# Sixteen bias copies, two first tiles projected together, and block forward substitution in an 8-core hybrid encoder kernel

### What is the reference?

```python
def group_bias(rel_bias_g, dil, half):              # layer A: T5 relative bias, one row of 384 per head
    rel = (kk - W - qq) * dil
    return transpose(rel_bias_g[t5_bucket(rel)], (2, 0, 1))

def dilated_attention_mixer(h, w_in, w_out, rel_bias):
    proj = h @ w_in
    ...                                             # per group: softmax(q k^T * scale + bias) v, with lse
    return (softmax_mix(outs, lses) * silu(z)) @ w_out

def chunk_gated_delta(q, k, v, beta, g):            # layer B, per head and direction
    A = where(strict, einsum('cd,sd->cs', kb, kc) * decay, 0.0)
    sol = triangular_solve(A, rhs, lower=True, unit_diagonal=True)
    ...                                             # then a scan over the chunks, with a state per direction
```

### Which lines change?

The bias rows are copied 16 times, not 128 times, straight from SBUF (one DMA a group), and the skewed tiles are read back by 24 DMAs of 16 partitions. Each group's bias has its own semaphore, and DVE waits for it ahead of the first softmax step of that group. The constants that only layer B uses, and the two weight tiles, are loaded behind x; tiles 2 and 3 ahead of the bias. The spread `rstd` stays in PSUM (banks 6, 7), DVE reads it there in halves of 512 columns. `project_two` projects tiles 0 and 1 together, the second into `ps_s`.

For the inverse, `low` keeps its blocks below the diagonal blocks: POOL zeroes the four 32x32 diagonal blocks (`low_cut`, four memsets of 32x384) in place of the two multiplications by masks. With M = D·low (`carry`) the inverse is built as D + M(D + M(D + M·D)): three products of one matmul a unit (`first_rows`, `second_rows`, `last_rows`). DVE adds after each, into `part_inv`, which takes the place of `low1`.

```diff
-            for j in range(2):
-                load_w(j, j, j)
             load_x(xT, 0, KD)
+            for j in range(2):
+                load_w(j, j, j)
+            for dst, src in late_consts:
+                sp.dma_start(dst, src).then_inc(late_loaded, 16)
             sp.wait_ge(rows_copied, NG + 1)
-            sp.dma_start(bias_rows.ap().rearrange("(g h) r -> h g r", g=NG), rows[:, :, :]).then_inc(rows_stored, 16)
-            sp.wait_ge(rows_stored, 16)
-            sp.dma_start(bias_copies.ap(), bass.AP(bias_rows, 0, [[REL, NG * HEADS], [0, P], [1, REL]])).then_inc(rows_copied_out, 16)
-            sp.wait_ge(rows_copied_out, 16)
+            for g in range(NG):
+                sp.dma_start(bias_copies.ap()[g], rows[:, g, :].unsqueeze(1).broadcast_to([HEADS, SKEW, REL])).then_inc(rows_copied_out, 16)
...
+                for g in (1, 0):
+                    for p in range(0, P, SKEW):
+                        sp.dma_start(bias01[g][p:p + SKEW, :, :],
+                                     skewed(g, REL0 - BAND - p, 4 * BAND)).then_inc(bias_loaded[g], 16)
...
             def sequence():
+                load_w(2, 2, 0)
+                load_w(3, 3, 1)
                 load_bias()
...
+            def project_two():
+                for k in range(KD + 1):
+                    if k < KD:
+                        ...
+                        lo_ready(k, 0)
+                        rank_k(ps_proj, 0, k)
+                    if k:
+                        rank_k(ps_s, 1, k - 1)
...
-            project_first(0, 0)
-            project(0, 0, 48, 72)
+            project_two()
+            project(0, 0, 96, 24)
             pe.wait_ge(v_padded, 1)
             first_scores(0, 0, 2)
...
                 for k in range(KD):
-                    dve.scalar_tensor_tensor(out=x_sb[:, k, :], in0=x_sb[:, k, :], scalar=..., in1=rstd, ...)
+                    for n in range(2):
+                        dve.wait_ge(rstd_spread, m * 2 + (n + 1))
+                        mv = dve.scalar_tensor_tensor(out=x_sb[:, k, half], in0=x_sb[:, k, half], scalar=..., in1=ps_rstd[n][:, :], ...)
...
 # POOL, front(h)
-                pool.tensor_tensor(low1, low, masks[:, 1:2, :].broadcast_to([P, NU, P]), ALU.mult).then_inc(low1_done, 1)
                 pool.wait_ge(blocks_stored, h * 64 + 64)
-                pool.tensor_tensor(low, low, masks[:, 2:3, :].broadcast_to([P, NU, P]), ALU.mult).then_inc(low2_done, 1)
+                for b in range(NB):
+                    r = slice(BLK * b, BLK * b + BLK)
+                    pool.memset(low[r, :, r], 0.0).then_inc(low_cut, 1)
...
 # DVE, head(h): part_inv = inv + psum, for the first and the second product
+                def add_rows(g, made, base, out):
+                    dve.wait_ge(made, G0 + (g + 1))
+                    dve.tensor_tensor(part_inv[:, u, :], inv[:, u, :], psum[base + g % 2]..., ALU.add).then_inc(out, 1)
                 for g in range(UNIT_GROUPS):
-                    (two adds: inv_t += psum[4 + g % 2]; inv += psum[6 + g % 2])
+                    add_rows(g, first_made, 4, first_out)
                     ...
+                for g in range(2):
+                    add_rows(g, second_made, 6, second_out)
                 if more:
                     convolve(h + 1, 2, 0, 2)
                 for g in range(UNIT_GROUPS):
                     ...
+                    if g == 0:
+                        add_rows(2, second_made, 6, second_out)
...
 # ACT, head(h): one take_group round fewer (x2 is gone), take_keys(h + 1, 1) stands alone
```

More of the change, by code:

```diff
@@ L44 @@
 REL0 = 191
+SKEW = 16
 NUM_BUCKETS = 32
@@ L266, in program @@
         sumsq = take(S)
-        rstd = take(S)
+        used[0] += S
         x1_own = take(KD, OWN)
@@ L727, in project_first @@
                 for k in range(KD):
[L728 to L738, removed]
+                    lo_ready(k, m)
+                    gate_products(k)
+                    rank_k(ps_proj, 0, k)
             def gate_products(k):
@@ L867, in head, with carry @@
                     mm.then_inc(inv_turned, 1)
-                def first_x(g):
+                def carry(g):
                     pe.wait_ge(inv_t_out, G0 + (g + 1))
                     if g > 1:
[L873 to L898, removed]
+                        pe.wait_ge(carry_out, G0 + (g - 1))
                     for j in range(4):
@@ L1108, in scale @@
                                           [P, NC // 2, P]), ALU.mult).then_inc(rstd_diagonal, 1)
[L1109 removed]
                 for k in range(KD):
[L1111 to L1113 removed]
+                    for n in range(2):
+                        dve.wait_ge(rstd_spread, m * 2 + (n + 1))
+                        half = slice(HALF * n, HALF * n + HALF)
+                        mv = dve.scalar_tensor_tensor(out=x_sb[:, k, half], in0=x_sb[:, k, half],
+                                                      scalar=normw[:, layer, k:k + 1], in1=ps_rstd[n][:, :],
+                                                      op0=ALU.mult, op1=ALU.mult)
+                    mv.then_inc(h_scaled, 1)
                     if k % 2:
@@ L1684, in rms @@
                                scale=1.0 / D, bias=eps_c[:, :]).then_inc(rms_done, 1)
-                for n in range(2):
-                    act.wait_ge(rstd_spread, m * 2 + (n + 1))
-                    act.activation(rstd[:, HALF * n:HALF * n + HALF], ps_proj[n][:, :],
-                                   ACT.Copy).then_inc(rstd_out, 1)
             def split_h(m):
@@ L1937, in head @@
                     square_q(h + 1)
-                act.wait_ge(vw_made, h * UNIT_GROUPS + UNIT_GROUPS)
-                for g in range(UNIT_GROUPS):
-                    take_group(g, x2_made, 2, xm, x2_out)
-                    if more and g == 0:
-                        take_keys(h + 1, 1)
                 if more:
+                    take_keys(h + 1, 1)
                     decays(h + 1, 0, NU if h == 0 else IN_UNITS)
```

167 lines of the change are left out of this document (94 added, 73 removed).

### What did one profiled run look like?

The page is one execution under the profiler, slowest core; times in us unless marked ns, Lnnn a source line. Parts: engine busy times, 40 slices in busy tenths (PEclk is TensorE's granted clock), DMA queues, the critical chain, the costliest instruction groups (busy, mean ns, idle before and its releaser), DMA issues. The chain is left out here.

```text
span 1579.0 us, 19603 instructions; the slowest of 8 cores (1556.9 to 1579.0 us)
## 1 busy us (share of the span) xinstructions
PE 1312.3 (83%) x7319; PEld 1125.3 (71%) x7319; DVE 920.0 (58%) x1724; ACT 609.9 (39%) x1425; POOL 370.4 (23%) x180
## 2 busy tenths in 40 slices
PE   2369999999999999994977678788888887886776
PEld 1258888888888888874746577777776777776655
DVE  4513235324532453245676978878788888788633
ACT  3214343434343434342336153625344444444322
POOL 1311112111111111103243322223232323223013
PEclk9879999999999999996978889998999999897778
DMA  7430221022102210213112120212121312121002
GB/s 183 98 100 28 68 55 41 28 68 54 41 28 68 56 40 27 55 41 127 54 54 62 50 63 25 64 31 64 31 64 24 71 19 63 31 56 33 11 27 80
DMA packets 77529, 86.09 MB, mean 55 GB/s; under 512 B 30524, under 2 KB 62044, under 8 KB 77180
## 3 DMA queue, kind: packets, MB, share of 16 engines
q1 hardware_dynamic: 77436, 84.85, 20.6%
HBM read 75.16 MB, written 14.39 MB: 57 GB/s over the span
## 5 line engine op out<-in xcount | busy, mean ns | idle before, releaser
L2063 POOL TENSOR_TENSOR w_lo<-w_raw,w_hi 128x1024 fp32r<-128x1024 f32 (+1 forms) x88 | 209.3, 2380 | 819.5 <-ACT w_hi L1701 819.5
L557 PE MATMUL bank<-h_hi,w_hi 128*128 128x512 f32 x688 | 283.2, 412 | 31.7 <-DVE arena L1124 27.3
L557 PE MATMUL bank<-h_hi,w_lo 128*128 128x512 f32 x688 | 272.5, 396 | 0.0
L557 PE MATMUL bank<-h_lo,w_hi 128*128 128x512 f32 x688 | 271.5, 395 | 0.0
L1151 DVE SCALAR_TENSOR_TENSOR arena<-bank,arena 128x384 f32<-128x384 f32 (+2 forms) x96 | 51.6, 538 | 250.6 <-PE bank L628 250.3
L557 PEld LDWEIGHTS bank<-h_hi,w_hi 128*128 128x128 f32 x688 | 131.7, 191 | 56.6 <-ACT w_hi L1701 27.7
L557 PEld LDWEIGHTS bank<-h_hi,w_lo 128*128 128x128 f32 x688 | 131.0, 190 | 29.0
L557 PEld LDWEIGHTS bank<-h_lo,w_hi 128*128 128x128 f32 x688 | 131.8, 192 | 23.5
L1449 DVE TENSOR_TENSOR arena<-arena 48x30 f32<-48x30 f32 (+14 forms) x240 | 124.4, 519 | 9.4 <-DMA arena<-blocks 2.8
L1701 ACT ACTIVATE w_hi<-w_raw 128x1024 fp32r<-128x1024 f32 (+1 forms) x88 | 89.5, 1020 | 95.9 <-PE bank L557 43.5
L585 PE MATMUL bank<-h_hi,w_hi 128*128 128x512 f32 x240 | 103.7, 432 | 17.3 <-ACT arena L1834 8.7
(11 more groups left out here) (243 smaller groups left out, 2595.3 us busy)
## 6 DMA issues: line engine op xcount, KB each, us to landing
w_raw<-d_wA SPq DMA_DIRECT2D x40, 512.0 KB, 3.6
w_raw<-d_wB SPq DMA_DIRECT2D x40, 512.0 KB, 3.9
arena<-d_xT SPq DMA_DIRECT2D x16, 512.0 KB, 10.1
arena<-gate_rows SPq DMA_DIRECT2D x24, 256.0 KB, 5.9
bias_copies<-bias_rows SPq DMA_DIRECT2D x1, 4608.0 KB
arena<-xch SPq DMA_DIRECT2D x8, 528.0 KB, 4.1
xch<-arena SPq DMA_DIRECT2D x4, 528.0 KB, 5.7
xch<-arena SPq DMA_DIRECT2D x8, 264.0 KB, 4.0
```

The costliest lines, as they stand in the source:

```text
L557: mm = pe.matmul(ps_proj[n][:, :], wt, ht, start=(r == 0), stop=(r == per - 1))
L2063: pool.tensor_tensor(w_lo[:, b, 0:n], w_raw[:, b, 0:n], w_hi[:, b, 0:n].bitcast(F32), ALU.subtract).then_inc(w_lo_done, 1)
```

### What were the times without the change?

| what | us |
|---|---|
| median of 3 runs | 1586.76 |
| lowest, highest run | 1580.9, 1590.41 |
| the profiled execution: its own time | 1581.0 |
| span of its slowest core (core 6) | 1579.0 |
| PE busy, of this span | 1312.3 (83%) |
| DVE, ACT, POOL busy | 920.0, 609.9, 370.4 |

### What was expected?

PE was taken to bound layer A; in the heads neither PE nor DVE was full, so small waits counted. The terms summed to -69.5 us from 1581.0, giving 1511.5, and 1517 with 5.8 added; range 1500 to 1541.

### Faster or slower?

The kernel now needs 4.5% less time.

The changed kernel takes 1513.96 us (median of 4 runs, 1513.42 to 1514.36); before takes 1588.59 us in the same set (median of 4). The ratio is 0.9549, with a 95% interval of 0.9524 to 0.9573: 4.5% faster. The forecast was 1517, in a range of 1500 to 1541. Some runs, such as one of 1688.27 us of before here, fell in a slower state of the chip; the ratios, and all medians but the 1588.59, leave them out (without it, before has 1586.76).

A forecast was written before the change was run, and what follows sets the result against it.

The forecast's parts named there:

- Term 1: Opening, to the first scores: PE becomes the bound, bias loads are covered, first scores at 71.2 us instead of 110.89; -39.7 us.
- Term 7: Last head: 12 products fewer, against three adds moved behind; -2 us.
- Term 5: The inverse in the heads: same end within half a microsecond; 0, bounds 1.5 us a head either way, 10 in all.
- The 5.8 us: Whole kernel: amount by which the median of the runs lay above the profiled execution, added to the forecast.
- the head period kept its 82 us: Heads: the sign by which the forecast would be most wrong; it expected heads some 79 us apart.
- Terms 2 and 4: Norm of layer B, earlier start and a PE wait gone, -3.3 us; front of head 0, substitution starting earlier, -3.6 us.
- Term 3, with 6: Six scans: POOL's mask multiplications stop holding DVE, -23.9 us; two heads entering the scan at PE's low level, +3.
- The first rival: Heads: time PE gets back in the scans is lost again at the next wait; 1538 us, chance 0.15.

The follow-up runs named there:

- x_last: Changed kernel with all constants and both weight tiles issued ahead of x, as before the change; 1517.4 us, ratio 0.9578 to the kernel before.
- rstd_sbuf: Changed kernel with ACT copying the reciprocal root from PSUM to SBUF again, read there in steps of 1024 columns; 1519.5 us.
- masks_back: Changed kernel with POOL's two multiplications of 128x1536 put back in each head, their values unused; 1538.0 us.
- before_late: Kernel before the change, with POOL's mask add and weight split of the inverse waiting for gate_outputs; 1564.3 us, ratio 0.9891.
- pool_late: Changed kernel with POOL waiting for gate_outputs before its mask add and weight split in the inverse; 1495.5 us, ratio 0.9460 to the kernel before.
- open_only: Kernel before the change with all of the opening part alone, the inverse as before; 1543.2 us, ratio 0.9755.

### Why was the prediction right, and where it was wrong?

The forecast of the time held (1514.0 against 1517), in part by luck, through errors that cancel: terms 1 and 7 were too small by 3.2 and 3.3 us, term 5 left out a loss of 8.8, and the 5.8 us added at the end didn't come. The forecast said that it would be most wrong if the head period kept its 82 us. Heads 1 to 5 went from a mean of 82.7 us to 81.9, where 79 was expected. So this sign very nearly came in, and of the 66.4 us between the profiles 42.9 came from the opening.

- **Term 1** had the right mechanism. It was short by 3.2 us: DVE's adds of x ended 4.8 us earlier and not 2.5 (x_last, which undoes the order of the loads alone, gives 3.8 of them back), and PE needed 24.9 us to tile 2 with its wait, not 25.8. That PE becomes the bound and the bias is hidden was seen.
- **Terms 2 and 4** came out within 0.3 us. rstd_sbuf confirms the first by undoing it: 3.0 us from the sums to the turn of the gates.
- **Term 3, with 6,** gave what was forecast, 20.9 us, and masks_back takes 18.9 of it back. Inside it the split was off: I had 6.5 us from fewer low-level products and charged 3. The low-level fills counted in the six scans (records of 0.6 us or more) fell from 43 to 35 only, 8 x 0.207 = 1.7 us, since all six heads of after enter the scan at the low level (0.82 mean clock in the inverse stretch, before 0.85 to 0.96); each is back at the high one after six or seven fills. So nearly all of the 3.5 us a head comes from DVE's time.
- **Term 5 failed**: "I come to the same end within half a microsecond". The order of adds was worked out rightly, as before_late against pool_late shows, but with DVE's durations of one head of before. In that head POOL's mask add and split cost DVE 1.6 us; in after they fall whole on the q convolution, with the gate behind it, and cost 3.6. I had read that POOL holds DVE, and charged it only where the diff removed a POOL operation. The 1.5 us a head of its bound were too narrow for the five middle heads (2.2); the 8.8 in all stay inside its 10.
- **Term 7** was short: the inverse of the last head is 2.7 us shorter (scan from 22.2 and not 24.9 us behind the store), and what follows another 2.4, of which the output projection may have a part (its products took 28.7 to 33.6 us over the profiles); no run separates it.
- **The 5.8 us** between profile and median didn't carry over: the four runs of after lie within 1 us. Its cores start layer A together and its heads take 81.6 to 82.0 us, where before's took 79.2 to 84.9.
- **The range:** its lower end of 1500 doesn't come out of the bounds named for terms 1 and 5. With x 5 us earlier, no wait for tile 2 and the whole 10 us of term 5 they give 1517 - 2.5 - 1 - 10 = 1503.5. The result isn't touched by that.

The first rival (the heads give nothing) was wrong as to the scans and half right as to the period: of the forecast 3.5 us a head, 2.2 were lost again at the next wait in five heads. Open is why the load of the gate rows lands at other times: in after it is issued 5.3 us behind the store and POOL gets it at 14.8, in open_only at 10.7.

### What carries over to other kernels?

Treat POOL's operations that read SBUF as if they stood in DVE's queue: for each one, look up in the timeline which DVE operation it stands on, in every stage and not only where the diff touches it. If that operation is on the chain, place POOL by a wait under DVE's idle time or under DVE operations with a bank as an operand; here one such wait gave about 1% (1.2 by the medians, 0.9 by the ratios to before), and with a changed order 2.4% (2.0 by the ratios). When heads are compared, split the period at an event that all have, or a loss in one stage hides in the gain of another.

### What did the runs show of the hardware?

An operation of DVE with two operands in SBUF that meets a POOL operation reading SBUF stands still: 48x108 in 2.85 us against 0.27, 128x256 in 1.2 to 2.45 against 0.43. The same time of POOL leaves a DVE operation with one operand in a bank alone (0.69 us under L2099 in pool_late, 3.18 us for twelve under the split in reordered). The Trainium skill (SBUF — State Buffer, section Who interferes with whom) states both: a DVE instruction with two SBUF inputs contends with a GpSimd one that reads SBUF, and one with at most one SBUF input doesn't, outside the two-port modes. These rows agree. One more row shows that counting whole tiles isn't enough: the `TENSOR_SCALAR` of 128x256 (L1388), with one tile and a column of factors from SBUF, took 1.25 us under POOL's mask add in after and 0.35 in pool_late. What makes it meet POOL was not told apart. POOL's four memsets of 32x384, which only write, held nothing:

```profile
1146.17 1.84 POOL L2117 MEMSET arena<- 32x384 f32 x4
...
1146.42 0.24 DVE L1467 TENSOR_TENSOR arena<-arena 48x84 f32<-48x84 f32 x1
1146.98 0.27 DVE L1467 TENSOR_TENSOR arena<-arena 48x108 f32<-48x108 f32 x1
```
